# Twenty loads of modulation sums moved from VectorE to GpSimd

### Which function is being tuned?

```python
def modulation(cond, w, b):
    return jnp.split(jax.nn.silu(cond) @ w + b, N_MOD, axis=-1)
...
        ml = modulation(c[:, None, :], w_mod[l], b_mod[l])
        mc = modulation(c_ctx[None, None, :], w_mod[l], b_mod[l])
...
        hl = adaln(xl, g[0], ml[0], ml[1])
        hc = adaln(xc, g[0], mc[0], mc[1])
        yl, yc = mixer(hl, hc, w_in[l], w_out[l], ...)
        xl = xl + ml[2] * rms_norm_2(yl, g[1])
        xl = xl + ml[5] * rms_norm_2(swiglu_2(adaln(xl, g[2], ml[3], ml[4]), w_ffn_in[l], w_ffn_out[l]), g[3])
```

### Which lines change?

The sums of twenty loads (groups 1 and 2 of layer 2's modulation and the three groups of layer 3's) leave VectorE's program. GpSimd makes them, each as a `tensor_scalar` (the weighting) followed by a `tensor_tensor` (the addition); the products of the second condition are written over the weights, those of the first into a temporary of 1024. GpSimd waits for each of its own instructions before the next. The loads, their slots and order, and TensorE's sums stay where they were. The diff also gives two pairs of semaphores one name each, to make room.

```diff
         ring4_flat = ring[4][:, :, :].rearrange("p k n -> p (k n)")
+        mod_tmp = part(ring4_flat, 0, 1024)
...
-                def scan_mods(n):
-
-                    load, kk = divmod(n, 2)
-                    mods_half(L, SCAN_MODS[L], 4 + load, kk)
-
                 units = W * HEADS
-                if L in SCAN_MODS:
-                    scan_mods(0)
-                    scan_mods(1)
...
-                        if n < 14:
-                            scan_mods(n + 2)
...
-                def mods_between(p, which):
-
-                    steps = [8 * (p // 3) + 3 * (p % 3) + n for n in range((3, 3, 2)[p % 3])] if p < 12 else \
-                        [32 + 3 * (p - 12) + n for n in range(3)]
-                    for n in steps[which]:
-                        load, at = divmod(n, 8)
-                        if at == 0:
-                            mods_begin(L, 3, load)
-                        mods_part(L, 3, load, at // 4, at // 2 % 2, at % 2)
...
-                    if L == 2:
-                        mods_between(p, slice(0, 2))
...
-                    for i in range(11, 14):
-                        vector_mods(i, slice(None))
...
-                    for i in (14, 15):
-                        vector_mods(i, slice(None))
...
+            c = Count()
+            last_load = [None]
+
+            def mods_of_load(M, n):
+
+                g, r = divmod(n, 4)
+                j, use = mod_at[M, n]
+                conds = conds_of(M)
+                pool.wait_ge(landed2[j], 32 * use)
+                if r == 0 and last_load[0] is not None and (M, g) != (3, 2):
+                    pool.wait_ge(rows_ready, summed_at[last_load[0]])
+                last_load[0] = M, g
+                for kk in range(2):
+                    for h in range(2):
+                        w = slot_k2048[j][:, kk, 1024 * h:1024 * (h + 1)]
+                        for i, cn in enumerate(conds):
+                            acc, by = mod_sums(2, M, i, g, h), cond[:, 2 * r + kk, cn:cn + 1]
+                            first = r == kk == 0
+                            to = acc if first else w if i == len(conds) - 1 else mod_tmp
+                            pool.wait_ge(pool_sums, c.at(pool_sums))
+                            ins = pool.tensor_scalar(to, w, by, None, ALU.mult)
+                            if not first:
+                                ins.then_inc(pool_sums, 1)
+                                pool.wait_ge(pool_sums, c.up(pool_sums))
+                                ins = pool.tensor_tensor(acc, acc, to, ALU.add)
+                            if (kk, h, i) == (1, 1, len(conds) - 1):
+                                ins.then_inc(freed2[j], 1)
+                                pool.wait_ge(freed2[j], use + 1)
+                            else:
+                                ins.then_inc(pool_sums, 1)
+                                c.up(pool_sums)
...
+            pool.wait_ge(cond_ready, 1)
+            pool.wait_ge(x_ready, start_x(2))
+            for n in range(4, 12):
+                mods_of_load(2, n)
+            pool.wait_ge(x_ready, start_x(2) + T_OUT[2])
+            for n in range(12):
+                if n == 8:
+                    pool.wait_ge(hb_done, hidden_at[2] + 4 + PAIR_STEPS[2])
+                mods_of_load(3, n)
```

More of the change, by code:

```diff
@@ L459, in program @@
         sums_linked = sem("sums_linked")
+        pool_sums = sem("pool_sums")
         mods_ready = sem("mods_ready")
@@ L477, in program @@
         act_copied = sem("act_copied")
-        v_normed = sem("v_normed")
+        sgu_parts = sem("sgu_parts")
         pool_made = sem("pool_made")
@@ L481, in program @@
         sgu_mixed = sem("sgu_mixed")
-        sgu_gated = sem("sgu_gated")
         conv_done = sem("conv_done")
-        conv_sum = sem("conv_sum")
+        conv_summed = sem("conv_summed")
         conv_written = sem("conv_written")
         conv_squared = sem("conv_squared")
-        conv_ssum = sem("conv_ssum")
         mix_ready = sem("mix_ready")
@@ L1181, in mixer1 @@
                 pe.wait_ge(act_copied, c.up(act_copied))
-                pe.wait_ge(v_normed, c.up(v_normed))
+                pe.wait_ge(sgu_parts, c.up(sgu_parts))
                 for t in range(TX):
@@ L1203, in mixer1 @@
                         tag(mm)
-                mm.then_inc(conv_sum, 1)
+                mm.then_inc(conv_summed, 1)
                 return w_out
@@ L1210, in conv_squares @@
                     mm = pe.matmul(psum[:, 7, 0:SEQ], ones[:, :], conv_sq[:, ch, :], start=(ch == 0), stop=(ch == CC - 1))
-                mm.then_inc(conv_ssum, 1)
+                mm.then_inc(conv_summed, 1)
             def out_proj1(L, w_out):
@@ L1232, in out_proj1 @@
                 conv_squares()
-                pe.wait_ge(sgu_gated, c.up(sgu_gated))
+                pe.wait_ge(sgu_parts, c.up(sgu_parts))
                 rows(1, 1, pool)
@@ L2182, in mixer1 @@
                 act.activation(conv_sq, conv_y, ACT.Square).then_inc(conv_squared, 1)
-                act.wait_ge(conv_ssum, c.up(conv_ssum))
+                act.wait_ge(conv_summed, c.up(conv_summed, 2))
                 act.activation(lnw[:, 1, :], psum[:, 7, 0:SEQ], ACT.Sqrt, bias=eps[:, :], scale=1.0 / CONV_W)\
@@ L2595, in mods_begin @@
                     dve.wait_ge(given_back, at)
-                    if r == 0 and (M, g) != (3, 2):
+                    if r == 0:
                         dve.wait_ge(rows_ready, summed_at[last_group])
@@ L2776, in mixer1 @@
                     ins = TT(v_n[:, t, :], v_n[:, t, :], sgu_ln[:, 2 * L + 1, :], ALU.add)
-                ins.then_inc(v_normed, 1)
+                ins.then_inc(sgu_parts, 1)
                 taps(order[51:])
@@ L2788, in mixer1 @@
                     ins = TT(mixT[:, 5:5 + CC, at], uT[:, :, at], v_n[:, t, :].rearrange("p (j q) -> p j q", j=CC), ALU.mult)
-                ins.then_inc(sgu_gated, 1)
+                ins.then_inc(sgu_parts, 1)
                 dve.wait_ge(conv_done, c.up(conv_done))
-                dve.wait_ge(conv_sum, c.up(conv_sum))
+                dve.wait_ge(conv_summed, c.up(conv_summed))
+                c.up(conv_summed)
                 link(TS(lnw[:, 0, :], psum[:, 7, 0:SEQ], 1.0 / CONV_W, None, ALU.mult))
@@ L3130, in pair_sums @@
                     q_made = c.up(dve_link)
-                    if L == 2:
-                        mods_between(p, slice(2, None))
                     dve.wait_ge(gu_done, gu_before[L] + 4 * p + 4)
@@ L3580, in _ @@
                     over = moe(0)
-                    counts, load = c.mark(), list(last_load)
+                    counts = c.mark()
                     with dve.If(over == 0):
@@ L3584, in _ @@
                     c.back_to(counts)
-                    last_load[:] = load
                     with dve.Else():
```

### What did one profiled run look like?

The page is one execution under the profiler, slowest core; times in us unless marked ns, Lnnn a source line. Parts: engine busy times, 40 slices in busy tenths (PEclk is TensorE's granted clock), DMA queues, the critical chain, the costliest instruction groups (busy, mean ns, idle before and its releaser), DMA issues.

```text
span 2678.3 us, 42259 instructions
## 1 busy us (share of the span) xinstructions
PE 2610.3 (97%) x18796; PEld 1422.7 (53%) x18796; DVE 1086.6 (41%) x2168; ACT 462.8 (17%) x990; POOL 43.9 (2%) x74
## 2 busy tenths in 40 slices
PE   6999999999999999999999998999999999989998
PEld 4558647433433334334344445558886445555783
DVE  3533457210110110201123778746666432264574
ACT  1110001200000100000013434321110023433110
POOL 0000000001001001000000000000000000000000
PEclk8999999999999999999999999999999999999999
DMA  9978865699999999999992341024343442112551
GB/s 316 330 247 325 329 219 199 217 388 405 413 409 409 409 405 413 398 411 407 405 361 94 144 152 52 33 94 140 112 158 132 174 146 79 63 64 95 163 182 65
DMA packets 230885, 639.98 MB, mean 239 GB/s; under 512 B 14980, under 2 KB 97160, under 8 KB 205032
## 3 DMA queue, kind: packets, MB, share of 16 engines
q1 hardware_dynamic: 227624, 628.92, 62.1%
q0 software_dynamic: 2496, 6.19, 0.6%
q10 hardware_dynamic: 576, 2.10, 0.2%
HBM read 632.31 MB, written 6.95 MB: 239 GB/s over the span
## 4 chain that ended last, share of the span: by engine, by line
PE 91%; DVE 4%; SPq 2%; ACT 1%; DMA 1%; issue 1%; DVEq 0%; ACTq 0%
PE banks L1928 22%; PE banks L1674 13%; PE banks L1947 11%; PE banks L1812 8%; PE banks L1363 6%; PE banks L1421 6%; PE banks L1723 5%; PE banks L1260 3%; PE banks L1627 3%; PE banks L1765 2%; PE banks L1220 2%; PE banks L993 2%; DMA sb_weights<-ada_w 1%; SPq L744 1%; PE banks L1129 1%; DVE sb_gate_bc L2990 1%
## 5 line engine op out<-in xcount | busy, mean ns | idle before, releaser
L1928 PE MATMUL banks<-sb_weights,sb_arena 128*32 128x512 f32 (+1 forms) x3840 | 364.3, 539 | 0.2 <-ACT sb_arena L2467 0.2
L1928 PEld LDWEIGHTS banks<-sb_weights,sb_arena 128*32 128x32 f32 x3840 | 129.2, 110 | 231.2 <-issue 210.8
L3474 DVE TENSOR_TENSOR sb_hT<-sb_hT,banks 128x256 f32<-128x256 f32 (+1 forms) x96 | 53.6, 558 | 481.2 <-ACT sb_hT L2493 419.8
L1812 PE MATMUL banks<-sb_weights,sb_arena 128*128 128x512 f32 x528 | 229.4, 594 | 1.5 <-ACT sb_gate_bc L2089 1.5
L1928 PE MATMUL banks<-sb_arena 128*32 128x512 f32 (+1 forms) x2304 | 219.8, 539 | 0.0
L1947 PE MATMUL banks<-sb_weights,sb_hT 128*32 128x512 f32 (+1 forms) x2240 | 182.7, 486 | 0.0
L2493 ACT ACTIVATE sb_hT<-banks 128x256 f32<-128x256 f32 (+1 forms) x96 | 34.3, 358 | 772.5 <-PE banks L1928 772.4
L1812 PEld LDWEIGHTS banks<-sb_weights,sb_arena 128*128 128x128 f32 x528 | 99.4, 190 | 125.8 <-issue 123.9
L1363 PE MATMUL banks<-sb_weights,sb_hT 128*128 128x512 f32 (+1 forms) x400 | 162.4, 563 | 1.4 <-ACT sb_mod_rows L2204 1.4
L1421 PE MATMUL banks<-sb_hT,sb_weights 128*128 128x512 f32 (+1 forms) x384 | 154.9, 557 | 0.0
L1928 PEld LDWEIGHTS banks<-sb_arena 128*32 128x32 f32 x2304 | 77.5, 110 | 137.7 <-issue 126.1
(11 more groups left out here) (388 smaller groups left out, 3090.3 us busy)
## 6 DMA issues: line engine op xcount, KB each, us to landing
sb_weights<-moe_w_gate SPq DMA_DIRECT2D x70, 1024.0 KB, 14.7
sb_weights<-moe_w_up SPq DMA_DIRECT2D x70, 1024.0 KB, 18.8
sb_weights<-moe_w_down SPq DMA_DIRECT2D x70, 1024.0 KB, 17.4
sb_weights<-w_mod SPq DMA_DIRECT2D x48, 1024.0 KB, 6.9
sb_weights<-w_ffn_in SPq DMA_DIRECT2D x44, 1024.0 KB, 7.7
sb_arena<-moe_w_gate SPq DMA_DIRECT2D x42, 1024.0 KB, 15.1
sb_arena<-moe_w_up SPq DMA_DIRECT2D x42, 1024.0 KB, 19.7
sb_arena<-moe_w_down SPq DMA_DIRECT2D x42, 1024.0 KB, 17.7
```

What stands on the lines that cost most here:

```text
L1812: mm = pe.matmul(psum[:, bank, :], ffT[:, 8 * kb + k, t * P:(t + 1) * P], ring[j][:, k, :], start=(kb == 0 and k == 0), stop=(kb == 2 and ...
L1928: mm = pe.matmul(psum[32 * q:32 * q + 32, expert_bank(u, g), 0:2 * w], ex_hT[:, half * GROUPS + g, k, :], wts[:, q, :, :, :], start=(k == ...
L3474: TT(ex_hb[:, r % 2, 0:w].rearrange("p (b i c) -> p b c i", c=GROUP, i=4), *by_four, ALU.mult).then_inc(hb_done_e, 1)
```

### What were the times without the change?

| stretch of layer 2, us | length | PE busy | DVE busy | POOL busy | granted PE clock |
|---|---|---|---|---|---|
| 1440 to 1485, projections and attention | 45.00 | 45.00 | 28.73 | 0.00 | 1.00 |
| 1485 to 1520, the same | 35.00 | 35.00 | 27.99 | 0.00 | 1.00 |
| 1535 to 1602, the same | 67.00 | 67.00 | 49.03 | 0.00 | 0.99 |
| 1613 to 1700, the recurrent scan | 87.00 | 78.34 | 78.46 | 0.00 | 0.98 |
| 1794 to 2042, feed-forward, gate and up | 248.00 | 247.57 | 164.09 | 0.00 | 1.00 |
| 2042 to 2176, feed-forward, down | 134.00 | 134.00 | 50.58 | 0.00 | 1.00 |

### Did it help?

Run time went up by 10.7%.

The changed kernel took 2968.7 us (median of 4, 2966.07 to 2969.47) against 2681.9 us before: ratio 1.1069, 95% interval 1.1055 to 1.1083. The profiled execution has a span of 2966.2 us; over it TensorE is busy 88% (97% before) and GpSimd 29%.

What follows compares the result with a forecast made beforehand. TensorE was taken to set the time, waiting in order for GpSimd's chains of 115 us per group: 2682 + 32 + 37 + 5 - 2 = 2754 us, range 2712 to 2815 us.

Steps and rivals of the forecast that it cites:

- the direction and the place: Slower by over 0.2%, at 91%, with TensorE waiting at its sums of GpSimd's groups.
- VectorE's freed time: VectorE's removed work, at sums that are ready before TensorE gathers them: credited at most 2 us.
- three of the five: Sums TensorE would wait for: 32 us and 37 us at the first two, some 5 us at the last named.
- The step that failed: GpSimd's chain for four loads, 32 weightings and 28 additions of 128x1024: taken as 115 us, between 92 and 154.
- GpSimd's fill of 128x512 in 0.52 us: Nearest GpSimd operation in the profile, which only writes; sized each stream of 128x1024 at 1.04 us.
- The form of sum: Time before plus TensorE's waits, less VectorE's credit: 2682 + 32 + 37 + 5 - 2 = 2754 us.
- the gaps that the prediction read: Time for GpSimd per group: 83 and 78 us in the projections, then 125 and about 110 us for later groups.
- the prediction's own upper bound of 154 us: A GpSimd group of four loads when the stream written is counted too, at 1.04 us per stream.
- The first group of the feed-forward stage: GpSimd's first group in that stage: the stage has room for it, so no wait was added.
- The 205 us: VectorE work that goes: 160 instructions, most of 1.279 us, on an engine that ends no wait here.

### Why was the prediction wrong: the direction and the place held, GpSimd's weighting was sized too short?

**What held.** The prediction said that TensorE is full where the sums stand, that VectorE's freed time is worth nothing, and that TensorE, which takes its work in order, would wait in front of sums (three of the five) for GpSimd's groups of four loads. That is what the trace of the changed kernel shows, for all five. TensorE sat idle 81.0, 86.3, 6.7, 44.4 and 53.9 us before the five sums, each time until GpSimd's last addition of the group: 272 of the 287 us. With the passes cut to 32 columns, and all instructions and waits kept, the kernel was as fast as before (ratio 1.0002, 0.9992 to 1.0012).

**The step that failed** is the time that GpSimd takes for a group of four loads, put at 115 us as an estimate between 92 and 154. It measured 163 us (1437.67 to 1600.93 us for the first). The bounds came from GpSimd's fill of 128x512 in 0.52 us, counted once for every stream. For the addition this was fair: 2.08 us was the lower bound, 2.35 us was measured. For the weighting, sized at 1.04 to 2.08 us, it was not: it takes 2.85 us undisturbed and 2.98 us in the mean, longer than the addition although it reads one tensor fewer, and above both bounds. 32 weightings at 2.87, 28 additions at 2.35 and 60 pauses of 0.09 us, which the prediction did not count, make the 163 us of that group; with additions and pauses as measured, 115 us leave 1.37 us for a weighting, less than half of what it takes.

**The form of sum was right.** With 163 us in the place of 115, the gaps that the prediction read between the points where TensorE needs a group (83, 78, 125 and 110 us) give 163 - 83 = 80, 163 - 78 = 85, 163 - 125 = 38 and 163 - 110 = 53 us, and 2936 us. Measured were 2969 us. The range to 2815 us was too narrow twice over: the prediction's own upper bound of 154 us for a group gives 71 + 76 + 29 + 44 us in the same sum, some 2900 us, which already lies outside it, and the weighting exceeded that bound too. The first group of the feed-forward stage was said to have room, and TensorE waited 6.7 us for it. GpSimd took 187.8 us there (1939.45 to 2127.21 us) and not 163: in two places, 12.0 us together, it stood still in front of the first weighting of a load that had been issued only 8 to 9 us earlier, and its passes ran beside VectorE's and were longer (the weightings 3.25 us in the mean). The 205 us that VectorE was to be freed of were 181 in busy time (905.6 instead of 1086.6 us); that changes nothing, since they are worth nothing.

**The main cause**, then: an operation that VectorE does in 1.28 us costs GpSimd 5.36 us in two instructions, one behind the other. A group takes 163 us where TensorE left 80, and TensorE waits for the rest. Runs with less work on GpSimd bear it out. With the weighting made as a two-input multiplication (1.98 us instead of 2.98) TensorE's waits before the sums fell from 272 to 115 us and the kernel took 2876 us instead of 2969. With the first two of the five groups given back to VectorE it took 2797 us, and the three waits that were left kept their size (6.6, 44.4 and 53.5 us).

**What the prediction did not have** is that GpSimd holds up VectorE. In the changed kernel VectorE is busy 1002.1 us, and 905.6 us for the same instructions when GpSimd's passes are cut to 32 columns. The two timelines of the changed kernel side by side (start us, us, instruction), first GpSimd, then VectorE:

```profile
2089.92 2.35 POOL L3589 TENSOR_TENSOR sb_arena<-sb_arena,sb_weights 128x1024 f32<-128x1024 f32 x1
2092.37 3.68 POOL L3585 TENSOR_SCALAR sb_weights<-sb_weights,sb_cond 128x1024 f32<-128x1024 f32 x1
2096.13 2.36 POOL L3589 TENSOR_TENSOR sb_arena<-sb_arena,sb_weights 128x1024 f32<-128x1024 f32 x1
```

```profile
2090.29 2.53 DVE L3086 TENSOR_TENSOR sb_mixT<-sb_weights 128x512 f32<-128x512 f32 x1
2092.74 0.68 DVE L3087 TENSOR_TENSOR sb_weights<-sb_weights 128x512 f32<-128x512 f32 x1
2093.34 1.52 DVE L3089 TENSOR_TENSOR sb_mixT<-sb_mixT,sb_weights 128x512 f32<-128x512 f32 x1
...
2096.80 1.98 DVE L3114 TENSOR_TENSOR sb_arena<-sb_arena 128x256 f32<-128x256 f32 x1
2098.70 0.41 DVE L3115 TENSOR_TENSOR sb_arena<-sb_arena,banks 128x256 f32<-128x256 f32 x1
```

VectorE's addition begun at 2090.29 us, under GpSimd's, ends at 2092.82, half a microsecond after GpSimd's own end at 2092.27; it is 0.68 us of work. The two behind it run under a weighting: the first takes its usual 0.68 us, the second 1.52 instead of 0.69, and the weighting grows too, from 2.85 to 3.68 us. The one begun at 2096.80 again lasts to the end of GpSimd's addition. So an addition of GpSimd makes VectorE wait to its end; a weighting shares the loss, at most a factor of about two for VectorE. Counted over VectorE's instructions of these sizes with two tensors in SBUF, from 1955 to 2127 us: all 17 that began under an addition ended 0.27 to 0.56 us after it, and none of the 61 that began under a weighting took more than 2.3 times its usual time. The Trainium skill (GPSIMD Engine Reference, Specifications) says that GpSimd's SBUF interfaces are shared with VectorE, with contention against its instructions in a 2-port performance mode or with two SBUF inputs. For two SBUF inputs the runs agree: with GpSimd's additions beside it an instruction of 0.42 us took 1.05 us in the mean, while one with an input in PSUM stayed at 0.41.

By itself this is no small cost: 100 additions on GpSimd that nothing waits for made the kernel before 95.7 us slower (ratio 1.0360), and with the additions alone left in the changed kernel, whose sums come nearly in time, 59 us stayed. It is also the likely reason why the two-input multiplication gained only 92 us though it took 157 us of waiting away, though no run takes it out alone: VectorE's busy time rose from 1002.1 to 1159.1 us, and in the feed-forward stage of that kernel (1925 to 2200 us) all 37 of the counted instructions that began under GpSimd's multiplication ended after it, as under an addition. In the change itself most of it hides, since TensorE waits for GpSimd anyway: the waits at the sums leave 287 - 272 = 15 us for everything else. Ten of those 15 us fall between the second sum and the third. What the hold-up adds to the 272 us through GpSimd's own longer passes is at most some 21 us: (2.98 - 2.85) x 140 = 18 us for the weightings and (2.38 - 2.35) x 98 = 3 us for the additions; it was not separated further.

### What carries over to other kernels?

Before work is moved to an idle engine, compare the length of its chain there with the gap between the points at which the full engine needs the results, and size each instruction by a measured one of the same form on that engine: here a fill was no guide to a multiplication by a scalar. Freed time on an engine that ends no wait is worth nothing (905.6 instead of 1086.6 us busy, same time). And work on GpSimd is not free even if nobody waits for it, as long as VectorE is near the critical path with instructions that read two inputs from SBUF. A shorter pass on GpSimd can give back less than it saves, if it holds up the neighbour more: 157 us less waiting bought 92 us here.

### What did the runs show of the hardware that was not expected?

- On GpSimd a `tensor_scalar` over 128x1024 float32 took 2.82 us with a constant and 2.98 us with a scalar per partition; a `tensor_tensor` multiplication by the same column, repeated, took 1.98 us, and a `tensor_tensor` addition of two full tensors 2.35 us. It is not the addition as such that is slower than the multiplication: a tensor added to itself took as little as 1.89 us, as did the multiplication by the column. The Trainium skill (GPSIMD Engine Reference, Engine selection) calls one-input operations roughly line-rate and two-input ones about half as fast as on VectorE; here the one-input form was the slowest of the three, and the measurement decides.
- A running `tensor_tensor` of GpSimd, addition or multiplication, holds a VectorE instruction with two SBUF inputs until it ends, up to 2.58 us for 0.42 us of work, and a VectorE weighting with one tensor input was lengthened too (0.75 to 1.52 us in the mean); beside a running `tensor_scalar` some take their usual time and some about twice that (0.68 and 1.52 us for 128x512), and the `tensor_scalar` is lengthened from 2.85 to 3.7 us (4.2 at most).
- TensorE's granted clock was 1.00 while it worked from 1440 to 1519 us. Without work from 1530 to 1601 us, and through the sum behind that wait (1601 to 1605 us), it was 0.50, which is the lower of its two levels (1.2 and 2.4 GHz); from 1612 to 1640 us, at work again, it was 1.00. The matmuls of the sums took 1.06 us instead of 0.59 us: some 2 us a sum, beside waits of 44 to 86 us.
